# Expert weights through a ring: the last pair of experts written apart, and another order of the second pair's loads

## The diff under test

The load order of the first two pairs is written out: single-chunk loads for the second pair's first two chunks, its chunks 4 to 7 in the spare buffers, its first four down chunks into ring slots 4 to 7, and only then its gate/up chunks from 8 on. The last pair has code of its own on TensorE, ScalarE and VectorE: the first expert's down projection follows the second's gate/up at once, the second's stands behind it, each with its own copy and combine; the output halves of a down projection lie in the two halves of the partitions. Three of the four matmuls that add h to the sum, and the four that add the down bias, move from the first two pairs into the last. In the final norm half of the last row tile is multiplied by the gain on VectorE and by the root on ScalarE. Steady pairs keep their loads and their order.

```diff
...
+        put_last = extra_pair[0][:, 0:512].rearrange("p (b t c) -> p b t c", b=2, t=T)
+        y_last = extra_pair[0][:, 512:1536].rearrange("p (b c) -> p b c", b=2)
...
+        def slot_of(kind, n):
+
+            if kind == FIRST and RING <= n < 2 * UP_CHUNKS:
+                return n
+            if kind == SECOND and 4 <= n < 8:
+                return RING + n - 4
...
+        def up_loads(kind):
+
+            if kind == SECOND:
+                return [(0, 1), (1, 1)] + [(n, 2) for n in range(2, 2 * UP_CHUNKS, 2)]
+            size = 2 if kind in (FIRST, LAST) else UP_LOAD
+            return [(n, size) for n in range(0, 2 * UP_CHUNKS, size)]
+
+        def down_loads(kind):
+            size = 1 if kind == LAST else DOWN_LOAD
+            return [(n, size) for n in range(2 * UP_CHUNKS, PAIR_CHUNKS, size)]
...
+        def down_part(kind, n):
+
+            at = n - 2 * UP_CHUNKS
+            if kind == LAST:
+                return at // 4, at % 4
+            return (at % 2, at // 2) if DOWN_ROWS == 2 else (at // 2 % 2, at // 4 * 2 + at % 2)
+
+        def down_chunk(kind, b, m):
+            return next(n for n in range(2 * UP_CHUNKS, PAIR_CHUNKS) if down_part(kind, n) == (b, m))
+
+        def turn_of(n):
+
+            if n < 2 * UP_CHUNKS:
+                return n
+            b, m = down_part(STEADY, n)
+            return 2 * UP_CHUNKS + 2 * m + b
...
-            for n in (0, 2):
-                used(sp_, 0, n + 1)
-                ring_up((2, 3), n)
-            for n in range(2 * UP_CHUNKS, PAIR_CHUNKS):
-                used(sp_, 0, n - RING)
-                ring_down((0, 1), n)
-
-            def refill(p, experts, start=0):
-
-                for n in range(start, 2 * UP_CHUNKS, 2):
-                    used(sp_, p - 1, n + 1 + RING) if n < RING else used(sp_, p, n + 1 - RING)
-                    ring_up(experts, n)
-                for n in range(2 * UP_CHUNKS, PAIR_CHUNKS):
-                    used(sp_, p, n - RING)
-                    ring_down(experts, n)
-
-
-            for n in range(2):
-                used(sp_, 0, RING + 2 * n + 1)
-                up_pair((2, 3), len(extra) + 2 * n, extra_pair[n], extra_landed[n])
-
-            refill(1, (2, 3), 2 * len(extra))
-            refill(2, (4, 5))
-            with sp_.Fori(3, PAIRS) as p:
-                refill(p, (p * 2, p * 2 + 1))
+                load_up((0, 1), FIRST, n, 2)
+
+
+            for n, size in up_loads(SECOND):
+                if n < 4:
+                    used(sp_, 0, n + size - 1)
+                    load_up((2, 3), SECOND, n, size)
+            for n, size in down_loads(FIRST):
+                used(sp_, 0, n + size - 1 - RING)
+                load_down((0, 1), FIRST, n, size)
+            for n, size in up_loads(SECOND):
+                if 4 <= n < 8:
+                    used(sp_, 0, n + size - 1 + 8)
+                    load_up((2, 3), SECOND, n, size)
+            for n, size in down_loads(SECOND):
+                if n < 20:
+                    used(sp_, 0, turn_of(n + size - 1))
+                    load_down((2, 3), SECOND, n, size)
+            for n, size in up_loads(SECOND):
+                if n >= 8:
+                    used(sp_, 0, turn_of(n + size - 1 + RING)) if n < RING else used(sp_, 1, n + size - 1 - RING)
+                    load_up((2, 3), SECOND, n, size)
+            for n, size in down_loads(SECOND):
+                if n >= 20:
+                    used(sp_, 1, n + size - 1 - RING)
+                    load_down((2, 3), SECOND, n, size)
+
+            def refill(p, kind, experts):
+
+                for n, size in up_loads(kind):
+                    if n < RING:
+                        used(sp_, p - 1, turn_of(n + size - 1 + RING))
+                    else:
+                        used(sp_, p, n + size - 1 - RING)
+                    load_up(experts, kind, n, size)
+                for n, size in down_loads(kind):
+                    used(sp_, p, n + size - 1 - RING)
+                    load_down(experts, kind, n, size)
+
+
+            with sp_.Fori(2, PAIRS - 1) as p:
+                refill(p, STEADY, (p * 2, p * 2 + 1))
+            refill(PAIRS - 1, LAST, (EXPERTS - 2, EXPERTS - 1))
...
+            def last_experts(p):
+
+                act.wait_ge(g_made, p * 2 + 1)
+                act.activation(sig, g_sb, ACT.Sigmoid, scale=ALPHA).then_inc(sig_made, 1)
+                act.wait_ge(act_turned, p * 2 + 1)
+                act.activation(actT[:, 0, :, :].rearrange("p j c -> p (j c)"), misc[:, 0, :], ACT.Copy)\
+                    .then_inc(actT_made, 1)
+                act.wait_ge(put_turned, p + 1)
+                act.activation(put_last.rearrange("p b t c -> p (b t c)"), misc[:, 1, :], ACT.Copy).then_inc(put_made, 1)
+                act.wait_ge(g_made, p * 2 + 2)
+                act.activation(sig, g_sb, ACT.Sigmoid, scale=ALPHA).then_inc(sig_made, 1)
+                act.wait_ge(act_turned, p * 2 + 2)
+                act.activation(actT[:, 1, :, :].rearrange("p j c -> p (j c)"), misc[:, 1, :], ACT.Copy)\
+                    .then_inc(actT_made, 1)
+                used(act, p, 19)
+                act.activation(y_last[:, 0, :], misc[:, 0, :], ACT.Copy).then_inc(y_first, 1)
+                preload(ACT.Sqrt)
+                used(act, p, PAIR_CHUNKS - 1)
+                act.activation(y_last[:, 1, :], misc[:, 2, :], ACT.Copy).then_inc(y_made["act"], 1)
...
-            def start_sum(t, half):
-                pe.matmul(wide[:, 2 * t + half, :], ident[:, :], h[:, t, half * BANK:(half + 1) * BANK], start=True,
-                          stop=False, skip_group_check=True)
-
-            start_sum(0, 0)
+            def add_h(t, half):
+                pe.matmul(wide[:, 2 * t + half, :], ident[:, :], h[:, t, half * BANK:(half + 1) * BANK],
+                          start=(t == half == 0), stop=False, skip_group_check=True)
+
+            def add_down_bias(t, half):
+                pe.matmul(wide[:, 2 * t + half, :], rgT[:, 1, t * P:(t + 1) * P],
+                          bias_down[:, half * BANK:(half + 1) * BANK], start=False, stop=False, skip_group_check=True)
+
+            add_h(0, 0)
...
+            def combine_last(b, t):
 
                 for half in range(2):
-                    last = pe.matmul(wide[:, 2 * t + half, :], put[:, t * P:(t + 1) * P],
-                                     y_sb[:, half * BANK:(half + 1) * BANK],
-                                     start=False, stop=False, skip_group_check=True)
+                    at = slice(SLOTS * half, SLOTS * (half + 1))
+                    last = pe.matmul(wide[:, 2 * t + half, :], put_last[at, b, t, :], y_last[at, b, :], start=False,
+                                     stop=False, skip_group_check=True)
                 return last
...
-                if first(p):
-                    start_sum(0, 1)
-                    start_sum(1, 0)
-                    start_sum(1, 1)
...
+                def in_first(k):
+                    if k in (1, 3, 5):
+                        add_h((k + 1) // 4, (k + 1) // 2 % 2)
+                    if k == 7:
+                        add_down_bias(0, 0)
+
+                def in_second(k):
+                    if k == 1:
+                        combine(p - 1, STEADY)
+                    if k == 3:
+                        pe.wait_ge(gu_freed, p * 2 + 1)
+                        turn_act(p, 0, misc[:, 0, :])
+                        pe.wait_ge(pick_gate_made, p + 1)
+                        for b in range(2):
+                            for t in range(T):
+                                for copy in range(2):
+                                    last = pe.matmul(misc[SLOTS * copy:SLOTS * (copy + 1), 1,
+                                                          (2 * b + t) * P:(2 * b + t + 1) * P],
+                                                     pick_gate[:, t, SLOTS * b:SLOTS * (b + 1)], ident[:, :],
+                                                     start=True, stop=True, skip_group_check=True)
+                        last.then_inc(put_turned, 1)
+                    if k == 5:
+                        for t, half in ((0, 1), (1, 0), (1, 1)):
+                            add_down_bias(t, half)
+
+                def down(b, bank, between):
+
+                    for m in range(DOWN_CHUNKS):
+                        chunk = down_chunk(LAST, b, m)
+                        chunk_landed(pe, p, LAST, chunk)
+                        for f in (2 * m, 2 * m + 1):
+                            for n in range(2):
+                                at = f % 2 * D + n * BANK
+                                last = pe.matmul(bank[SLOTS * n:SLOTS * (n + 1), :],
+                                                 actT[:, b, f % 4, SLOTS * (f // 4):SLOTS * (f // 4 + 1)],
+                                                 place(LAST, chunk, 1)[:, at:at + BANK],
+                                                 start=(f == 0), stop=(f == 7), skip_group_check=True)
```

(172 more changed lines are left out.)

106 lines of the change are left out of this document (63 added, 43 removed).

## The program it belongs to

```python
def expert_block(args):
    xb, e = args
    gu = xb @ w_gate_up[e] + b_gate_up[e]
    g_ = jnp.minimum(gu[..., ::2], SWIGLU_LIMIT)
    u_ = jnp.clip(gu[..., 1::2], -SWIGLU_LIMIT, SWIGLU_LIMIT)
    act = (u_ + 1.0) * (g_ * jax.nn.sigmoid(SWIGLU_ALPHA * g_))
    return act @ w_down[e] + b_down[e]
...
    yrows = yrows * row_gate[:, None].astype(yrows.dtype)
    out = jax.ops.segment_sum(yrows, row_tok, num_segments=t + 1)[:t]
...
        h = h + moe_ffn(rmsnorm(h, norm_moe[l]), w_router[l], b_router[l], w_gate_up[l], b_gate_up[l],
                        w_down[l], b_down[l])
    return rmsnorm(h, norm_final)
```

## Where the time went without the edit

| what | us |
|---|---|
| median of 3 runs | 1293.76 (1292.89 to 1294.83) |
| the profiled execution: its time, its span | 1292.09, 1290.1 |
| PE busy | 1181.8 (92%) |
| DMA queue of the weights | 86.4% of 16 engines' span |
| HBM rate, slices 11 to 14 of 40 (32 us each) | 369, 336, 361, 426 GB/s |
| HBM rate, slices 15 to 39, and the last | 424 to 429 GB/s, 237 GB/s |
| first pair on TensorE, from its first bias to the end of down | 356.25 to 408.49 |
| last combine begins, span ends | 1280.42, 1290.1 |

### One profiled run, no edit

The page is one execution under the profiler, slowest core; times in us unless marked ns, Lnnn a source line. Parts: engine busy times, 40 slices in busy tenths (PEclk is TensorE's granted clock), DMA queues, the critical chain, the costliest instruction groups (busy, mean ns, idle before and its releaser), DMA issues.

```text
span 1290.1 us, 15581 instructions
## 1 busy us (share of the span) xinstructions
PE 1181.8 (92%) x6158; PEld 638.7 (50%) x6158; DVE 362.3 (28%) x712; ACT 252.1 (20%) x389; POOL 229.2 (18%) x113
## 2 busy tenths in 40 slices
PE   6989999999899999999998989898898989898987
PEld 6978997888734434343442424242433424242423
DVE  3658865543412202121120111120211211111202
ACT  5776554455300000000000000000000000000002
POOL 6739956774200000000000000000000000000000
PEclk9989999999899999999999999999999999999999
DMA  8725624466988999999999999999999999999995
GB/s 219 217 92 164 196 99 136 158 197 230 369 336 361 426 425 424 425 427 425 427 424 429 424 428 426 427 425 426 427 424 427 425 428 425 429 424 429 424 426 237
DMA packets 81042, 454.48 MB, mean 352 GB/s; under 512 B 9888, under 2 KB 38736, under 8 KB 48240
## 3 DMA queue, kind: packets, MB, share of 16 engines
q1 hardware_dynamic: 79264, 452.85, 86.4%
q10 hardware_dynamic: 1744, 1.14, 0.3%
HBM read 452.92 MB, written 1.05 MB: 352 GB/s over the span
## 4 chain that ended last, share of the span: by engine, by line
PE 53%; DMA 22%; issue 11%; POOL 10%; DVE 3%; ACT 1%; POOLq 0%; DVEq 0%; SPq 0%
DMA ring<-in_w_gate_up_dram 22%; PE misc L1203 20%; PE misc L1260 17%; POOL w_lo L501 10%; PE misc L1172 5%; PE wide L905 2%; PE wide L883 2%; PE wide L1180 1%; PE misc L1189 1%; PE wide L912 1%; DVE scratch L1693 1%; DVE scratch L1709 1%; ACT scratch L817 1%; PE misc L1220 1%; PE misc L1084 0%
## 5 line engine op out<-in xcount | busy, mean ns | idle before, releaser
L1203 PE MATMUL misc<-ring,scratch 128*64 128x512 f32 x1984 | 445.6, 598 | 36.1 <-DMA ring<-in_w_gate_up_dram 36.1
L1203 PEld LDWEIGHTS misc<-ring,scratch 128*64 128x64 f32 x1984 | 134.6, 137 | 329.8 <-issue 252.3
L501 POOL TENSOR_TENSOR w_lo<-ring,w_hi 128x1024 fp32r<-128x1024 f32 x88 | 223.0, 2554 | 101.2 <-ACT w_hi L586 101.1
L1260 PE MATMUL misc<-ring,scratch 128*64 128x512 f32 x1024 | 223.3, 593 | 13.6 <-ACT scratch L817 13.6
L1692 DVE TENSOR_SCALAR scratch<-misc 128x512 f32<-128x512 f32 x32 | 22.1, 692 | 516.4 <-PE misc L1203 516.4
L1260 PEld LDWEIGHTS misc<-ring,scratch 128*64 128x64 f32 x1024 | 84.5, 137 | 141.3 <-issue 139.5
L586 ACT ACTIVATE w_hi<-ring 128x1024 fp32r<-128x1024 f32 x88 | 92.6, 1056 | 72.2 <-PE wide L883 44.8
L883 PE MATMUL wide<-aT_hi,w_hi 128*128 128x256 f32 x384 | 78.0, 285 | 3.8 <-DVE aT_lo L1358 3.8
L1172 PE MATMUL misc<-scratch,h 128*128 128x128 f32 x544 | 70.3, 289 | 10.6 <-DVE scratch L1693 9.1
L883 PE MATMUL wide<-aT_lo,w_hi 128*128 128x256 f32 x384 | 77.3, 283 | 0.0
L1172 PEld LDWEIGHTS misc<-scratch,h 128*128 128x128 f32 x544 | 67.1, 201 | 14.4 <-issue 12.9
(11 more groups left out here) (271 smaller groups left out, 967.3 us busy)
## 6 DMA issues: line engine op xcount, KB each, us to landing
ring<-in_w_gate_up_dram SPq DMA_DIRECT2D x124, 2048.0 KB, 22.8
ring<-in_w_down_dram SPq DMA_DIRECT2D x128, 1024.0 KB, 24.8
ring<-in_w_in_dram SPq DMA_DIRECT2D x20, 1024.0 KB, 5.3
ring<-in_w_kv_dram SPq DMA_DIRECT2D x8, 1024.0 KB, 5.2
ring<-in_w_out_dram SPq DMA_DIRECT2D x8, 1024.0 KB, 5.0
ring<-in_w_q_dram SPq DMA_DIRECT2D x4, 1024.0 KB, 5.0
ring<-in_w_o_dram SPq DMA_DIRECT2D x4, 1024.0 KB, 5.1
xbc<-in_w_gate_up_dram SPq DMA_DIRECT2D x2, 2048.0 KB, 11.0
```

What stands on the lines that cost most here:

```text
L501: pool.tensor_tensor(w_lo[:, n % UNITS, :, :], slot_view(slot)[:, KH * half:KH * (half + 1), :], w_hi[:, n % UNITS, :, :], ALU.subtract).t ...
L1203: last = pe.matmul(ps[SLOTS * half:SLOTS * (half + 1), n * BANK:(n + 1) * BANK], xsel[:, k, SLOTS * b:SLOTS * (b + 1)], weights(p, chunk)[ ...
L1260: last = pe.matmul(pair_ps[0][SLOTS * b:SLOTS * (b + 1), n * BANK:(n + 1) * BANK], actT[:, b, f % 4, SLOTS * (f // 4):SLOTS * (f // 4 + 1) ...
```

## On the chip

The kernel needs nearly the same time, 0.33% less.

The changed kernel takes 1290.22 us, median of 7 runs (1288.29 to 1291.35), beside 1293.76 us before (7 runs): 3.5 us less, ratio 0.9967, interval 0.9957 to 0.9977. The same kernel in a second comparison took 1291.5 us (10 runs) beside 1292.57 (13 runs): 1.1 us less, ratio 0.9986, interval 0.9977 to 0.9996. The gain is real in both, and small; how large is left at between 1 and 3.5 us.

What follows compares the result with a forecast made beforehand. The prediction took the stream of expert weights to bound the kernel from 410 us on. A 4.4 us gain in the stream and 1.2 us net at the end made 5.6 us, giving 1288.2 us, range 1285.0 to 1290.8 us.

Steps and rivals of the forecast that it cites:

- The stream bounds the kernel, and a gain before 410 us lasts to the end: Expert pairs: from 410 us weights stream at some 425 GB/s, 59 us a pair; time is saved only before or after.
- The new order closes the hole at 405 us; the first refill goes out a chunk earlier: Stream before 410 us: asking for slots 4 to 7 first closes 4.4 us idle; refilling after one chunk saves 1.7 us.
- About 1.6 us come back at the third pair's slots 4 and 5: Third pair's loads: the advanced stream waits for slots freed 3.5 us into the second pair's down phase, losing about 1.6 us.
- The sum of these three: Stream up to the third pair: both closed holes, 6 us, less about 1.6 us coming back, give a 4.4 us gain.
- TensorE is ahead there by three moved sums, 2.8 us; the moved biases stand only as a cost in the last pair: Second pair's down phase: TensorE arrives 2.8 us earlier through three moved sums; biases are counted only in the last pair.
- Down ends 0.5 us later in the last pair: Last pair: a needless gather (4.03 us) goes, but added matmuls enter where TensorE lags the loads; down ends 0.5 us later.
- The tail is 1.7 us shorter: After the last down phase: half the combine remains, worth 1.0 us; sharing the last output row is worth 0.7 us.
- Together 5.6 us, 1288.2 us, between 1285.0 and 1290.8: Whole kernel: 5.6 us saved, giving 1288.2 us; faster by over 0.2% had chance 0.88.
- The last pair's net with the tail: Last pair through the end: 1.7 us saved behind down, less about 0.5 us of later down, nets a 1.2 us gain.
- The strongest way to the other side: Last pair's matmuls don't overlap, its code is fetched late, the hole moves to the third pair: 1297 us; slower, chance 0.02.

## Afterwards

### Why the prediction was partly right

The main cause of the gain is that the stream of weights stands still less between the first and the third expert pair: the new load order closes the hole of 4.4 us at 400 to 410 us, and the matmuls moved out of the first two pairs (three sums of h, four down biases) keep most of it from opening again at the third. The last pair begins 4.3 us earlier, counted from the experts' first bias (865.25 us before, 860.95 and 860.94 in two profiles of the changed kernel). The last pair and the tail then give back 1.9 us of it (2.4 lost, 0.5 gained), which leaves 2.4 us by the profiles; the medians moved by 3.5 us in one comparison and by 1.1 in another.

- **The stream bounds the kernel, and a gain before 410 us lasts to the end.** Right only where TensorE frees the slots of the next pairs in time. With the new load order alone, what was gained at 400 us was lost again at the third pair. From 480 us on the gain did last, as far as the last pair's start. In the steady pairs TensorE goes on waiting for gate/up loads as before: 33.3 us in 40 waits between 480 and 1245 us, before 35.7 us in 42.
- **The new order closes the hole at 405 us; the first refill goes out a chunk earlier.** Right: DMA shares of 0.36 and 0.75 became 0.98 and 1.01. The refill's 1.7 us are seen beside the changed kernel with the old load order, whose experts began at the same time: shares of 0.43 and 0.42 in 355 to 365 us there, 0.44 and 0.75 in the changed kernel, 1.7 us. The kernel before, whose experts began 1.5 us earlier, can't be set beside it window by window.
- **About 1.6 us come back at the third pair's slots 4 and 5.** The size was right: the share of 450 to 455 us is 0.76 where it was 0.99, 1.2 us idle, or 2.0 us by its rate of 259 GB/s. The sum of these three was forecast at 4.4 us and measured at 4.3. That the two are so close is in part luck, as the next step shows.
- **TensorE is ahead there by three moved sums, 2.8 us; the moved biases stand only as a cost in the last pair.** The three sums did put it 2.6 us ahead, but the step missed the larger part. With the load order alone, and sums and biases in their old places, the last pair began only 0.35 us earlier and the kernel took 1291.86 us beside 1293.81. With the order and the three sums, but the down biases back behind the second pair, it began 1.4 us earlier. Only with the four biases moved as well did it begin 4.3 us earlier. So the biases, which the forecast counted nowhere as a gain, gave 2.9 of the 4.3; how much of that is their own time and how much a clock of 0.50 behind them stays open. With sums and biases moved and the old load order it began 2.6 us earlier. Order and moved work together give more than 0.35 and 2.6: the order takes the wait for a slot away, and the shorter work frees the next slots in time.
- **Down ends 0.5 us later in the last pair.** The direction was right, the size wrong; this term failed most. The last pair took 60.5 us instead of 58.1, 2.4 more. With the old load order the same code took 58.8, 0.75 more, which is near the forecast. The other 1.7 us are 16 matmul records that took 5.35 us instead of 3.65 at a lowered clock, behind three matmuls that fill 32 of 128 rows. The forecast had no term for the clock.
- **The tail is 1.7 us shorter.** It was 0.5 us shorter. The half combine gave most of its 1.0: down's end to the first square of the norm fell from 2.83 to 2.07 us, 0.76 less. The square waits behind a second load of the same table of ScalarE (1.28 us, from 1279.88). The Trainium skill, "ScalarE: Activation LUTs", section "What ACT_TABLE_LOAD costs", gives about 1283 ns for one such load, and this trace agrees with 1.28 us. The last row's sharing gave 0.64 us between the last reciprocal and the last output (1.61 to 0.97 us), as forecast with 0.7. But that was lost around it. The reciprocal came 0.20 us later, 3.80 us behind the first square's start instead of 3.60, since VectorE first multiplied by the gain (0.68 us). And from the last output to the span's end it took 3.14 us instead of 2.48 (3.1 to 3.5 in the five profiles with the shared row, 2.5 in the two without): both halves of the row are now done at once, and the issue of the stores ends 0.81 us behind the last output instead of 0.36.
- **Together 5.6 us, 1288.2 us, between 1285.0 and 1290.8.** The direction held in both comparisons; the first median, 1290.22, lies within the range, the second, 1291.5, does not. The last pair's net with the tail, forecast as a gain of 1.2 us, was a cost of 1.9, and the width of the range covers it.

The strongest way to the other side named matmuls that don't overlap, late code and a hole that moves. The first did not come true: the half combines, each matmul in one half of the rows, took 1.99 us for the 8 records that took 3.67 before. Fewer rows alone do not shorten them: the three bias matmuls, with 32 rows, took 2.84 us for 6 records. The Trainium skill, "TensorEngine Tiling (Array Packing)", section "Key Properties", says that different tiles of the array can run matmuls in parallel; the 1.99 us agree with it. The hole did move, by 1.2 us with sums and biases moved and by 3.5 with neither. Of late code there is no sign: the last pair shows no wait on TensorE but 0.70 us for a copy.

What stays open is why the clock fell. With the down biases put back behind the second pair the last pair took 56.4 us, 4.1 less, and the kernel 1288.8 us; so the work moved into the last pair, with the lowered clock behind it, lies on the path that sets the end. That the three matmuls in a row set the fall off was not shown.

### What to carry to other kernels

Where a queue of loads waits for slots, close a hole by looking at the next slot in the order as well: a hole that is filled by asking earlier comes back one round later unless the work that frees the slots also gets shorter (the order alone brought the last pair 0.35 us forward, with the moved matmuls 4.3). Work can be moved from a place where it holds up the loads to a place where it hides, but the last round of a pipeline is no such place: once TensorE stopped waiting for loads there, each moved matmul lay on the end of the kernel. When single runs differ by as much as the change, count from the last point that both kernels share.

### What the runs showed of the hardware

TensorE's granted clock fell in stretches without a gap on the engine. With the four 32-row bias matmuls put back behind the second pair it was 0.50 in 465 to 470 us, with TensorE busy throughout; the changed kernel, which has smaller matmuls and a wait of 1.36 us there, had 0.66 in one profile and 1.00 in the other, and the kernel before 0.73. In the last pair it was 0.89 over 1250 to 1265 us behind three of them in two profiles, and 1.00 in the one profile of the same code on TensorE with other loads. The work before the experts is the same in all kernels, yet it ended 1.5 to 2.0 us later in four of seven profiles. In three of the four the clock was 0.81 to 0.85 in 275 to 285 us, behind a wait of TensorE of 2.19 us that the kernel before has too, where it was 1.00 in the other profiles; in the fourth it was 0.51 in 75 to 80 us, where the kernel before had 0.68. The difference is near half of the change's effect in the first comparison.

In the changed kernel a lower clock at the third pair cost nothing at the end: with 0.66 and with 1.00 in 465 to 470 us TensorE was 1.7 us apart in that pair and 0.01 us at the last pair's start.
